# Eight cores, one hybrid decoder layer: the mixed rows stay in SBUF on five cores, and the last stage opens with another order of splits

### Which function is being tuned?

```python
u = rmsnorm(h, attn_pre_norm)
q_g, k_g, v_g, a_g, b_g, z_g, q_s, k_s, v_s = split(u @ w_in)
y_g = gated_deltanet(q_g, k_g, v_g, a_g, b_g, z_g, ...)   # its last step: rmsnorm(o) * silu(z); 512 columns
y_s = stick_breaking(q_s, k_s, v_s, sb_norm_w)            # its last step: rmsnorm(o) per head; 512 columns
mix = concatenate([y_g, y_s], axis=-1) @ w_out            # the mixed rows y: 1024 columns
h = h + rmsnorm(mix, attn_post_norm)
f = conv_glu_ffn(rmsnorm(h, ffn_pre_norm), w_ffn_up, ffn_conv_w, ffn_conv_b, w_ffn_down)
h = h + rmsnorm(f, ffn_post_norm)
```

### Which lines change?

In arms a, b and c the mixed rows get a place in SBUF that lives through all three stages. While the first stage still projects, the same place holds some of the weights that before were in `left` (`left_low`); the rows go there after them. The first stage writes its four tiles of gated output there, cut to the columns that are wanted; the second stage writes its four pairs there; the last stage reads them from it. The two kinds of stores, the loads and the waits on them are gone in these arms; arms d, e and f keep theirs. In all arms ScalarE and VectorE open the last stage with the split of the first weight, then the two halves of the rows, then the second weight; before it was both weights and then the rows.

```diff
+        self.w_kept = -(-self.w // P) * P if self.w <= 2 * P else self.w
+        self.keeps_y = tag in ("a", "b", "c")
...
@@ project_and_delta
         with ExitStack() as first:
-            left = Pool(nc, first, arm.tag + "g").sb("left", [P, NL - KEPT, 2, KT, P], F32R)
-        q, z, q_sq = (m_.sb(n, [P, GH, QW]) for n in ("q", "z", "q_sq"))
+            borrowed = KT * arm.w_kept // D if arm.keeps_y else 0
+            left = Pool(nc, first, arm.tag + "g").sb("left", [P, 2 * (NL - KEPT) - borrowed, KT, P], F32R)
+        if arm.keeps_y:
+            y_mixed = y_kept[:, 0:KT * W].rearrange("p (k n) -> p k n", n=W)
+        q, q_sq = (m_.sb(n, [P, GH, QW]) for n in ("q", "q_sq"))
+        z, wanted = (y_mixed[:, 0:GH], slice(QW - W, QW)) if arm.keeps_y else (m_.sb("z", [P, GH, QW])[:], slice(0, QW))
...
         def weights(i, part):
-            return kept[:, i, part] if i < KEPT else left[:, i - KEPT, part]
+            if i < KEPT:
+                return kept[:, i, part]
+            n = 2 * (NL - 1 - i) + 1 - part
+            if n < borrowed:
+                return left_low[:, n]
+            return left[:, n - borrowed]
...
             sp.wait_ge(out_ok, sum(len(out_lanes(s)) for s in OUT_STEPS))
-            sp.dma_start(y_t[0:GH].rearrange("t p k -> p t k"), z[:, :, QW - W:]).then_inc(y_stored, 16)
+            if not arm.keeps_y:
+                sp.dma_start(y_t[0:GH].rearrange("t p k -> p t k"), z[:, :, QW - W:]).then_inc(y_stored, 16)
...
-            sp.wait_ge(y_stored, 16)
+            if not arm.keeps_y:
+                sp.wait_ge(y_stored, 16)
             sp.wait_ge(next_in, 32)
...
@@ stick_breaking
-            for p in range(PAIRS):
-                sp.wait_ge(y_ok, p + 1)
-                sp.dma_start(y_t[GH + p], y[:, p, QW - W:]).then_inc(stored, 16)
-            sp.wait_ge(stored, 16 * PAIRS)
+            if not arm.keeps_y:
+                for p in range(PAIRS):
+                    sp.wait_ge(y_ok, p + 1)
+                    sp.dma_start(y_t[GH + p], y[:, p, QW - W:]).then_inc(stored, 16)
+                sp.wait_ge(stored, 16 * PAIRS)
             sp.wait_ge(next_in, 32)
...
-                nc.vector.scalar_tensor_tensor(out=y[:, p], in0=o[:, p], scalar=norm_pair[:, p:p + 1], in1=rstd[:, p],
+                to, cols_ = (y_kept[:, (GH + p) * W:(GH + p + 1) * W], slice(QW - W, QW)) if arm.keeps_y else (y[:, p], slice(0, QW))
+                nc.vector.scalar_tensor_tensor(out=to, in0=o[:, p, cols_], scalar=norm_pair[:, p:p + 1], in1=rstd[:, p, cols_],
                                                op0=ALU.mult, op1=ALU.mult).then_inc(y_ok, 1)
+            dve.wait_ge(y_ok, PAIRS)
...
@@ out_and_ffn (and the same in out_and_ffn_rows)
-        mix, h = m_.sb("mix", [P, KT, W]), m_.sb("h", [P, KT, W])
+        mix = y_kept[:, 0:KT * W].rearrange("p (k n) -> p k n", n=W) if arm.keeps_y else m_.sb("mix", [P, KT, W])
+        h = m_.sb("h", [P, KT, W])
...
-            for half, ks in enumerate(HALVES):
-                sp.dma_start(y_raw[:, ks], y_t[ks].rearrange("k p n -> p k n")).then_inc(y_in[half], 16)
+            if not arm.keeps_y:
+                for half, ks in enumerate(HALVES):
+                    sp.dma_start(y_raw[:, ks], y_t[ks].rearrange("k p n -> p k n")).then_inc(y_in[half], 16)
...
-            for un in range(2):
-                hi(un)
+            hi(0)
             for half, ks in enumerate(HALVES):
-                act.wait_ge(y_in[half], 16)
+                if not arm.keeps_y:
+                    act.wait_ge(y_in[half], 16)
                 nc.scalar.copy(y_hi[:, ks], y_raw[:, ks]).then_inc(yh_ok, 1)
+            hi(1)
...
-            for un in range(2):
-                lo(un)
+            lo(0)
             for half, ks in enumerate(HALVES):
                 dve.wait_ge(yh_ok, half + 1)
                 nc.vector.tensor_tensor(y_lo[:, ks], y_raw[:, ks], y_hi[:, ks].bitcast(F32), ALU.subtract).then_inc(yl_ok, 1)
+            lo(1)
...
             for half in range(2):
-                pe.wait_ge(y_in[half], 16)
+                if not arm.keeps_y:
+                    pe.wait_ge(y_in[half], 16)
                 keep_busy(nc, b_sum[:, 0:P], zeros[:], 3)
```

More of the change, by code:

```diff
@@ L119, in project_and_delta @@
 def project_and_delta(nc, arm, h0, pre_w, ident_d, w_in, conv_w_d, pick_d, a_log, dt_bias, norm_w_d, eye_d, half_tri_d,
-                      half_later_d, half_cum_d, half_eye_d, half_ones_d, proj, proj_q, u_d, m_d, t_d, tt_d, y_t, raw, u, w_sb):
+                      half_later_d, half_cum_d, half_eye_d, half_ones_d, proj, proj_q, u_d, m_d, t_d, tt_d, y_t, raw, u, w_sb, y_kept, left_low):
     NT, ROWS, W, QW, HEAD, tile_rows = arm.nt, arm.rows, arm.w, arm.made, arm.head, arm.tile_rows
@@ L1070, in evacuate_short @@
                 elif kind == "z":
-                    nc.scalar.activation(z[:, i], src[:, 0:QW], ACT.Silu).then_inc(evac_ok, 1)
+                    nc.scalar.activation(z[:, i], src[:, wanted], ACT.Silu).then_inc(evac_ok, 1)
                     act.wait_ge(evac_ok, NBK * NL + n + 1)
@@ L1309, in _ @@
                         to = q_sum[:, 0:wide(n)] if n < GH else z[:, i] if n <= LAST_Z else out[:, n % OS, 0:QW]
-                        nc.vector.tensor_tensor(to, bank("Q", n)[:, 0:wide(n)], set_b[:, n % 2, 0:wide(n)], ALU.add)\
+                        own = wanted if GH <= n <= LAST_Z else slice(0, wide(n))
+                        nc.vector.tensor_tensor(to, bank("Q", n)[:, own], set_b[:, n % 2, own], ALU.add)\
                           .then_inc(bank_use("Q", n)[0], 1)
@@ L1528, in _ @@
                         rows, win = out_rows(grp, section), out_cols(section)[1]
+                        if arm.keeps_y:
+                            unused = max(0, QW - W - win.start)
+                            rows = slice(rows.start + unused, rows.stop)
+                            win = slice(win.start + unused - (QW - W), win.stop - (QW - W))
                         nc.vector.scalar_tensor_tensor(
@@ L1802, in _, with stick_breaking @@
                     last.then_inc(ot_ps, 1)
-def stick_breaking(nc, arm, u_d, proj_q, w_sb, norm_pair_d, ident_d, head_ones_d, strict_d, y_t, raw, u, w_next):
+def stick_breaking(nc, arm, u_d, proj_q, w_sb, norm_pair_d, ident_d, head_ones_d, strict_d, y_t, raw, u, w_next, y_kept):
     KEY_BLOCKS, NT, W, QW, Q_TILES, HEAD = arm.key_blocks, arm.nt, arm.w, arm.qw, arm.q_tiles, arm.head
@@ L2271, in _, with out_and_ffn @@
                 nc.tensor.matmul(sums[p], head_ones[:], sq[:, p], start=True, stop=True).then_inc(sum_ok, 1)
-def out_and_ffn(nc, arm, y_t, x_t, w_units, post_w, pre_w, ones_d, conv_w_d, conv_b_d, ffn_post_w, out_t, stored, raw):
+def out_and_ffn(nc, arm, y_t, x_t, w_units, post_w, pre_w, ones_d, conv_w_d, conv_b_d, ffn_post_w, out_t, stored, raw, y_kept):
     OWN, W = arm.own, arm.w
@@ L2612, in _, with out_and_ffn_rows @@
             sums(2, KT - 1, OWN)
-def out_and_ffn_rows(nc, arm, y_t, h0, w_units, w_rows, post_v, pre_v, ident_d, conv_w_d, conv_b_d, ffn_v, out_r, stored, raw):
+def out_and_ffn_rows(nc, arm, y_t, h0, w_units, w_rows, post_v, pre_v, ident_d, conv_w_d, conv_b_d, ffn_v, out_r, stored, raw, y_kept):
     KC = 3
@@ L2635, in out_and_ffn_rows @@
         row_hi, row_lo = m_.sb("row_hi", [P, RG, D], F32R), m_.sb("row_lo", [P, RG, D], F32R)
-        y_flat = m_.sb("y_flat", [P, KT * W])
-        y_raw, hw = y_flat[:].rearrange("p (k n) -> p k n", n=W), y_flat[:].rearrange("p (r d) -> p r d", d=D)
+        y_flat = y_kept[:, 0:KT * W] if arm.keeps_y else m_.sb("y_flat", [P, KT * W])[:]
+        y_raw, hw = y_flat.rearrange("p (k n) -> p k n", n=W), y_flat.rearrange("p (r d) -> p r d", d=D)
         u_hi, u_lo = m_.sb("u_hi", [P, KT, W], F32R), m_.sb("u_lo", [P, KT, W], F32R)
@@ L2707, in load_w @@
                 sp.dma_start(w_raw(n), src).then_inc(w_in[n % RAW], 16)
-            for e, ks in enumerate(HALVES):
-                sp.dma_start(y_raw[:, ks], y_t[ks].rearrange("k p n -> p k n")).then_inc(y_in[e], 16)
+            if not arm.keeps_y:
+                for e, ks in enumerate(HALVES):
+                    sp.dma_start(y_raw[:, ks], y_t[ks].rearrange("k p n -> p k n")).then_inc(y_in[e], 16)
             for n in range(2, KT):
@@ L2796, in gated_high @@
                 nc.scalar.copy(g_hi[:, j % GR, HALO:], gated[:, j % CR]).then_inc(gh_ok, 1)
-            for n in range(2):
-                hi(n)
+            hi(0)
             for e, ks in enumerate(HALVES):
-                act.wait_ge(y_in[e], 16)
+                if not arm.keeps_y:
+                    act.wait_ge(y_in[e], 16)
                 nc.scalar.copy(y_hi[:, ks], y_raw[:, ks]).then_inc(yh_ok, 1)
+            hi(1)
             for n in range(2, KT):
@@ L2867, in taps @@
                                                    op0=ALU.mult, op1=ALU.add).then_inc(conv_ok, 1)
-            for n in range(2):
-                lo(n)
+            lo(0)
             for e, ks in enumerate(HALVES):
@@ L3003, in layer @@
```

(13 more changed lines are left out.)

### Where does the old version spend its time?

One profiled execution on the slowest core, in us unless ns is written; L12 is line 12 of the kernel. 1 busy time (PEld: TensorE's weight loads), 2 busy tenths in 40 slices (PEclk: granted clock), 3 DMA queues, 4 the chain that ended last, 5 costly groups with the idle time before them and its releaser, 6 DMA issues. The chain is left out here.

```text
span 927.5 us, 17768 instructions; the slowest of 8 cores (872.4 to 927.5 us)
## 1 busy us (share of the span) xinstructions
PE 835.9 (90%) x6734; PEld 742.2 (80%) x6734; DVE 564.1 (61%) x990; ACT 489.1 (53%) x942; POOL 311.2 (34%) x436
## 2 busy tenths in 40 slices
PE   3999999899898889858999999999769999999993
PEld 3888889888897778637878877878459999999993
DVE  4655589769956953423554354545644799998432
ACT  5778655775579446423332232323366766666431
POOL 2536434425466532210343133232300345444001
PEclk9899999999999999969999999999879999999997
DMA  7667794653435534105124040000066267665631
GB/s 253 171 148 153 146 187 108 137 162 89 139 77 149 124 80 91 43 22 168 53 85 138 1 132 14 1 1 1 1 229 205 69 183 202 187 203 170 207 102 45
DMA packets 100922, 108.34 MB, mean 117 GB/s; under 512 B 31051, under 2 KB 84811, under 8 KB 100833
## 3 DMA queue, kind: packets, MB, share of 16 engines
q1 hardware_dynamic: 100833, 107.16, 42.6%
HBM read 86.39 MB, written 20.74 MB: 116 GB/s over the span
## 5 line engine op out<-in xcount | busy, mean ns | idle before, releaser
L1553 PE MATMUL bg_ring<-bx_u,bg_kept 128*128 128x388 f32 (+6 forms) x728 | 121.7, 321 | 3.3 <-DVE bg_out L1285 3.3
L2550 PE MATMUL bf_b_acc<-bf_u_hi,bf_w_hi 128*128 128x244 f32 x416 | 116.6, 280 | 0.0
L2550 PE MATMUL bf_b_acc<-bf_u_hi,bf_w_lo 128*128 128x244 f32 x416 | 114.7, 276 | 0.0
L2550 PE MATMUL bf_b_acc<-bf_u_lo,bf_w_hi 128*128 128x244 f32 x416 | 114.3, 275 | 0.0
L1553 PEld LDWEIGHTS bg_ring<-bx_u,bg_kept 128*128 128x128 f32 (+1 forms) x728 | 104.9, 188 | 11.6 <-DVE bg_out L1285 4.2
L2013 POOL TENSOR_TENSOR bs_a_row<-bs_a_row,bs_c_row 128x768 f32<-128x768 f32 (+2 forms) x40 | 56.7, 1417 | 135.0 <-DVE bs_c_row L2110 135.0
L1553 PE MATMUL bg_ring<-bx_u,bg_left 128*128 128x388 f32 (+2 forms) x600 | 99.6, 323 | 2.2 <-DVE bg_out L1285 2.1
L1553 PEld LDWEIGHTS bg_ring<-bx_u,bg_left 128*128 128x128 f32 x600 | 94.4, 190 | 4.0 <-DVE bg_out L1285 2.8
L1285 DVE SCALAR_TENSOR_TENSOR bg_out<-bg_ring,bg_conv_w,bg_out 128x384 f32<-128x384 f32 (+2 forms) x120 | 68.1, 567 | 32.6 <-ACT bg_out L1055 29.5
L2550 PEld LDWEIGHTS bf_b_acc<-bf_u_lo,bf_w_hi 128*128 128x128 f32 x416 | 78.9, 190 | 0.1
L2550 PEld LDWEIGHTS bf_b_acc<-bf_u_hi,bf_w_hi 128*128 128x128 f32 x416 | 78.5, 189 | 0.1
(11 more groups left out here) (271 smaller groups left out, 1990.5 us busy)
## 6 DMA issues: line engine op xcount, KB each, us to landing
bx_raw<-w_units SPq DMA_DIRECT2D x34, 512.0 KB, 4.5
bf_w_more<-w_units SPq DMA_DIRECT2D x34, 512.0 KB, 4.4
bu_d<-bx_u SPq DMA_DIRECT2D x16, 512.0 KB, 7.4
bg_region<-bproj SPq DMA_DIRECT2D x26, 256.0 KB, 4.6
bx_raw<-w_in SPq DMA_DIRECT2D x12, 512.0 KB, 3.9
bx_u<-bu_d SPq DMA_DIRECT2D x4, 1536.0 KB, 8.8
bx_raw<-h SPq DMA_DIRECT2D x10, 512.0 KB, 4.8
bproj<-bg_out SPq DMA_DIRECT2D x24, 192.0 KB, 3.4
```

The lines of the kernel that those rows point to most:

```text
L1553: last = nc.tensor.matmul(to, weights(tile, wt)[:, k, 0:m], u[:, p, b % 2, k, cols], start=(j == 0), stop=(j == len(parts) - 1))
L2550: last = nc.tensor.matmul(result(r)[:, 0:n], w[:, s, k], right(k, v), start=(first and i == 0), stop=(final and i == len(parts) - 1))
```

### What were the times without the change?

| what | value |
|---|---|
| time, three runs | 932.89, 929.62 and 954.56 us; median 932.89 |
| the profiled execution's own time | 929.96 us |
| span of the slowest core in it (core 2, arm b) | 927.5 us |
| mean granted TensorE clock of that core | 0.968 |
| PE busy | 835.9 us, 90% |
| DVE, ACT, POOL busy | 564.1, 489.1, 311.2 us |
| DMA | 108.34 MB |

### What was expected?

The slowest core, core 2, was taken to set the time: 5.2 + 3.1 + 1.2 = 9.5 us off its 927.5 makes 918, with core 1 as floor at 913. From the 932.9 median: 923 us, between 916 and 929.5.

### Faster or slower?

The kernel now needs 0.77% less time.

The changed kernel took 927.45 us (median of 17 runs, 922.61 to 932.23). The kernel before took 936.23 us on the same chips (17 runs). The ratio of the two is 0.9923, with a 95% interval of 0.9905 to 0.9942: 7.2 us less, between 5.4 and 8.9. The profiled execution took 925.8 us; its slowest core spans 923.5 us against 927.5, so this pair of profiles shows 4.0 of the 7.2 us.

The account below looks back on a forecast made before the run.

Parts of the forecast that it names:

- The waits that go: Core 2, ends of the first two stages: waits for stores of the mixed rows vanish, 5.2 and 3.1 us gone.
- The first boundary: Core 2, first stage's end to second's start: without the store 0.5 of 5.8 us remains, 5.2 us gone.
- The second boundary: Core 2, VectorE's last pair to the last stage's start: 0.5 us remains, 3.1 us gone.
- The last opening: Core 2, last stage's start: row loads go, TensorE starts some 2 us sooner, waits again before first sum; 1.2 us gained.
- the strongest way to the other side: TensorE's clock falls for longer: half a slice more at 1.2 GHz costs about 12 us, giving 936; over 2% slower 0.03.
- the low clock of 0.6: TensorE in the slice after the first boundary: clock said to be at 0.6 of full speed.
- the floor: Core 1 keeps its stores and stays at 913 us, so even a larger gain on core 2 ends there, at 1.6%.
- Core 7: Core with the same two boundaries as core 2: falls below it, to about 910 us.

Follow-up runs that it names:

- The two halves: Changed kernel with the second stage's pairs through DRAM again: ratio 0.9936; changed kernel with the first stage's store and its wait put back: 934.27 us, ratio 0.9957.

### Why the time fell within the range, and which terms were off

The main cause of the gain is that core 2, which sets the time, no longer waits for stores to land at the ends of its first two stages. Without the first store the second stage starts 1.81 us after the last product into z instead of 5.79; without the others the last stage starts 1.14 us after VectorE's last row instead of 3.58. With the first store and its wait put back into the changed kernel the ratio rose from 0.9923 to 0.9957; with that store done twice in the kernel before, the ratio was 1.0037; with the second stage's stores put back into the changed kernel it was 0.9936. The change as a whole took 7.2 us off (0.9923, interval 0.9905 to 0.9942), where 9.5 us were forecast. The waits that go were named rightly. What the exit of a stage keeps for itself, the path of the last opening and the level of core 1 were not.

- **The first boundary was to give 5.2 us and gave 4.0.** The forecast left 0.5 us for the change of stage. What remains without a store is 1.81 us, the same in all four profiled kernels that lack it. The rest is the store: in the kernel before it was issued at 407.59 and took 3.8 us to land, and the second stage started some 2 us after that. The gap itself was read from the rows; what the stage change costs without a store was guessed. The page "DMA: Bandwidth & Descriptors" of the Trainium skill puts a transfer at 2.0 us plus its bytes at 436 GB/s, for the GpSimd path (section "Anatomy of one DMA — SWDGE (gpsimd) path"); the estimate by it for these 488 KB is 3.1 us. The measured 3.8 us, of a store issued by SyncE, decides.
- **The second boundary was to give 3.1 us and gave 2.4.** It is the same step: 1.14 us remain and not 0.5.
- **The last opening was to give 1.2 us and gave 1.1, by another path than the one named.** The forecast had TensorE start its first product 2 us sooner and then wait for the fifth weight again. Neither happened. The first product came 7.17 us after the stage's start against 7.23, since TensorE's own filling products (multiplications by zeros, 7.1 us of them) held it. In the kernel before, TensorE then sat idle 0.85 us ahead of its first sum, until ScalarE's square, which comes behind the fifth weight; in the changed kernel it did not wait at all. So the loads that went made the weight's path shorter only until TensorE's own work held the sum, and that the two sizes agree is in part luck. The paths end close together: with fewer filling products the first product came 3.1 us sooner, TensorE then idled 2.47 us for the square, and the first sum came only 0.5 us sooner. The size is also uncertain: in three profiles with all the rows loaded from DRAM the first sum came 13.8 to 14.6 us after the stage's start, in four with all of them in SBUF 12.2 to 13.1 us. The new order of the splits, tried alone, gave a ratio of 0.9999, and with the rows in SBUF the old order had the same opening (first product at 7.0, first sum at 12.6 us).
- **Nothing was to be given back, and on core 2 the second stage gave back 1.3 to 2.8 us.** The forecast carried each boundary's gain straight to the end. In four profiles in which core 2 waited for the first store, the part of its second stage behind the fourth weight took 254.8 to 254.9 us; in four without that wait, 256.2 to 257.6. It is lost in the last stretch, where the granted clock of TensorE averaged 0.80 to 0.85 with the wait and 0.65 to 0.79 without, the rest of the stretch being at 2.4 GHz and the low part at 1.2 GHz. The store put back alone brought the 254.9 us back. That the missing wait is the cause is not shown. Cores 3, 6 and 7 lost the same store, and there the part goes with the clock but not with the wait: in the changed kernel cores 3 and 6 took 253.4 us for it and core 7, with the same program, 256.1 us; with fewer filling products core 3 took 255.1 us and core 7 253.5. Each time the longer one had the lower clock, over the first 10.6 us of the part (0.68 and 0.84 against 1.00); at its end these cores ran 4 to 8 us at half clock either way. What makes the clock fall when it does is open. The page "TensorE: Matmul & The Clock Gate" of the Trainium skill (section on the HAM clock gate) says that the ramp differs from run to run of one kernel; the cores of arm a, which differ within one execution of one program, agree with that, and the clean parting on core 2 could still be the wait's doing or chance.
- **The clock was named as the strongest way to the other side, at 12 us.** It went that way, but by far less: core 2 spent some 6 us more at half clock at the end of its second stage (from 661.7 us to the end at 677.1, against 667.6 to 677.4), and the part behind the fourth weight took 1.6 us longer. The forecast also put the low clock of 0.6 behind the first boundary. The slice that shows it begins at 394 us, not at 417, and most of it lies ahead of the boundary; the slice from 417 is at 0.98 (the clock is the third number from the end):

```profile
394.20:417.40 23.20, 13.03 (x67) 8.90 (x68) 6.28 (x16) 5.99 (x16) 3.49 (x11) 0.66 0.07 22
417.40:440.60 23.20, 20.60 (x89) 16.60 (x89) 9.11 (x8) 8.87 (x10) 0.43 (x2) 0.98 0.54 167
```

- **The other 1.6 us that the second stage lost in the profiled pair are not the change's.** They come from the landing of its fourth weight, whose split began 9.32 us after the stage's start in the profile before and 9.5 to 11.0 us in the seven others, whichever way the store went.
- **Core 1 was to stay at 913 us and be the floor.** It has two levels. In 46 runs of the kernel before it spanned 908 to 918 us in 31 and 924 to 933 us in 15, and was never the slowest core. In the 17 runs of the changed kernel it stood at 907.7 to 913.0 in 8 and 919.6 to 927.7 in 9, and was the slowest in 4. So the floor is at times as high as core 2 itself. Whether the change made the higher level more frequent these counts do not show. In the profile after, core 1 lost those microseconds in its first 90 us, ahead of anything that the change touches in arm d, as its first window shows (clock, third number from the end, before and then after):

```profile
0.00:90.00 90.00, 52.77 (x412) 50.79 (x413) 42.62 (x82) 53.41 (x98) 27.70 (x40) 0.94 0.57 155
```
```profile
0.00:90.00 90.00, 53.89 (x330) 52.22 (x331) 35.09 (x69) 46.49 (x83) 26.77 (x40) 0.84 0.55 138
```

- **The time was to be 923 us and was 927.45.** 4.5 us apart, of which 3.3 lie in the base: the kernel before had a median of 932.9 us in three runs and 936.2 in seventeen. The rest lies in the gain, 8.8 us between the medians and 7.2 us by the ratio where 9.5 were forecast. Core 7 fell about as forecast, to a median of 909.7 us over the 17 runs (forecast 910).

The two halves, tried one at a time, gave 6.0 us (the first boundary) and 4.0 us (the second boundary and the opening); together they gave 7.2. Each interval is 5 us wide or more where one half was tried, so the sum does not contradict the whole, and the split between the halves is known only to some 3 us. On core 2 the end of the first stage lay anywhere from 404.8 to 413.4 us in the eight profiles, which is what makes single profiles a poor measure of the whole.

### What carries over to other kernels?

Look at the end of each stage for a store that the next stage, or only the stage's own exit, waits for: from the last result to the next stage's first instruction, that gap is paid on the slowest core, and a tile that stays in SBUF removes all but the exit itself (here 1.81 and 1.14 us remained). Take what the exit costs without a store from a boundary that has none, rather than guess it. And when an opening is reordered or filled, follow the chain to the first instruction that several engines must meet at; starting TensorE 3.1 us earlier was worth 0.5 us here, since that one then waited for a load further down the queue.

### What did the runs show of the hardware?

- TensorE's clock is at half for some time at the start and at the end of the second stage, and how long differs between profiles, and between cores that run the same program in one execution: core 3 and core 7 took 253.4 and 256.1 us for the same part of the stage in the changed kernel, and 255.1 and 253.5 us in the one with fewer filling products. On core 2 the part was 1.3 to 2.8 us longer in the four profiles without the 4 us pause of TensorE after the first stage than in the four with it; that this pause decides it is not shown.
- A 488 KB store from SBUF to DRAM, waited for on SyncE, held the next one off for 3.95 us (417.35 - 413.40) when it was done twice. In the kernel before it took 3.8 us to land, and the exit of the stage took some 2 us more (5.79 us in all).
